# Stick-breaking attention by a scan along the keys, in a one-core Trainium2 kernel

## The chip, the cores and the metric
The kernel runs on one core of a Trainium2 chip. A core has TensorE (matmuls; the profile calls it PE, its weight loads PEld), VectorE (DVE), ScalarE (ACT), GpSimd (POOL) and SyncE (SP, which issues DMAs here). Each engine works through a list of its own in order, and semaphores hold the lists together. The metric is device time in microseconds (us) of one launch; lower is better. A profile is one execution with every instruction recorded.

## The reference, cut to what matters
Two transformer layers in float32 on 1024 tokens of width 1024. The first layer mixes a dilated attention (branch a) and a stick-breaking attention (branch b), then comes a cross-attention and a gated MLP; the second layer is another attention block. The change is in branch b, 8 heads of 64, in blocks of 128 queries:

```python
z = jnp.einsum('bhqd,bshd->bhqs', qblk, kf)          # qf carries 1/sqrt(64)
mask = kpos[None, :] < tq[:, None]                   # strictly causal
log_keep = jnp.where(mask, jax.nn.log_sigmoid(-z), 0.0)
after = lax.cumsum(log_keep, axis=3, reverse=True) - log_keep
a = jnp.where(mask, jnp.exp(jax.nn.log_sigmoid(z) + after), 0.0)
return jnp.einsum('bhqs,bshd->bhqd', a, vf)
```

The weight of key s for query t is sigmoid(z_ts) times the product of (1 - sigmoid(z_tj)) over the keys j between s and t.

## The kernel before
The activations stand transposed, features on the partitions and the 1024 tokens along the columns, split into a high and a low part (`NH`, `NL`); so are the weight tiles (`WH`, `WL`), 128 features each, which SP loads, and GpSimd splits (L1109, L1111) when TensorE is done with the tile before (`tile_done`). A projection (`dense`) is 48 passes of 512 columns (`three`: L753, L754, L755, for 8 chunks and 2 halves) into a PSUM pair of 1024 columns; `pair[0]` and `pair[1]` are four of the eight PSUM banks, `bank[0..3]` the others.

Branch b is the stage `SB`. It follows the dilated attention, which ends with `gather` on VectorE (L1792) out of the two pairs, and is followed by the gate stage, which begins with two projections of the gates. `SB` takes the 8 heads two by two, a loop of two iterations with two head pairs in each (`q`). For each head pair TensorE projects queries, keys and values; ScalarE writes the high parts (L1287, L1293) and VectorE the low parts (L1850, L1855); the values are turned by eight transposes (L2584) and copied to `vS` (L1865).

The attention works on 24 pieces (`sb_units`) of 128 keys on the partitions and up to 512 queries in the columns, from the last keys to the first, in four interleaved chains. Per piece: `scores` on TensorE into a bank (L2538, L2540, the mask in L2543); |z|, exp and log on ScalarE (L1308, L1310, L1312); max(z, 0) plus that on VectorE (L1873), the softplus; its high and low parts (L1834, L1836); then `sums` on TensorE adds, into the same bank, a triangular matrix times both parts (L2553, L2555) and minus the column sums of all later pieces, a fp32 product with the running sum `accS` (L2561), which GpSimd adds up (L1144). ScalarE's exp of the bank gives the weights (L1322), and `products` multiplies them with the values (L2570) into a pair. TensorE's list runs two pieces ahead with scores; a filler of eight matmuls on constants (`busy`, L749) stands in front of the first sums. At the end ScalarE copies the outputs (L1326); later it splits all outputs (L1336, with VectorE at L1881), while TensorE works on the gates.

## Time and profile before

| What | Value |
|---|---|
| Median of 3 runs | 2984.39 us (2982.57 to 2986.64) |
| The profiled execution: span, its only time | 2980.6 us |
| Busy share of the span | PE 96%, DVE 51%, ACT 32%, POOL 27% |
| Stage SB, first projection to first gate projection | 419.96 to 791.27 us |
| Mean granted TensorE clock | 0.986 of full speed |

The span runs from the first to the last instruction; no other time of the profiled execution is given, and the median of the runs lies 3.8 us above it. Busy means that an instruction was being carried out, not that the engine ran at its peak. The granted clock is the share of TensorE's full clock that the chip let through: 1.00 is 2.4 GHz and 0.50 is 1.2 GHz.

### The profile page before, as it was taken

The page shows a single profiled execution, that of the slowest core. Times are in us where ns is not written, and L with a number is a line of the kernel's source. Part 1 is how long each engine was busy: PE and PEld are TensorE (multiplying, and loading weights), DVE is VectorE, ACT ScalarE, POOL GpSimd, SP SyncE. Part 2 cuts the span into 40 slices and gives each one's busy share as a digit, 9 for nine tenths or more (in the row PEclk, how much of TensorE's full clock was granted, in tenths as well). Part 3 has the DMA queues.
Part 4 walks back from the last instruction along what each step waited for, and adds up shares of the span by engine and source line. Part 5 has one row for each costly group of instructions (what it writes and reads, how often), then busy time and mean ns, then how long its engine had stood idle before and what let it go on. Part 6 is the DMA issues. An engine that isn't in the chain of part 4 may idle for free.

```text
span 2980.6 us, 36188 instructions
## 1 busy us (share of the span) xinstructions
PE 2870.9 (96%) x13519; PEld 2235.7 (75%) x13536; DVE 1507.4 (51%) x1789; ACT 947.7 (32%) x1536; POOL 803.3 (27%) x498
## 2 busy tenths in 40 slices
PE   6999999999999999999999999999999999999998
PEld 5888885666577776778888888887787777877766
DVE  6454556644543336454334444333426665377764
ACT  4322226655600003231212211122224444254441
POOL 5312203422333331113332332331121111221225
PEclk8999999999999999999999999999999999999999
DMA  5200100000111111001111111111201001000023
GB/s 191 92 22 22 43 8 15 22 21 19 66 49 47 43 44 36 29 15 57 43 49 49 46 46 49 48 43 43 85 23 37 16 22 26 11 6 6 16 102 118
DMA packets 166337, 128.57 MB, mean 43 GB/s; under 512 B 19264, under 2 KB 150048, under 8 KB 165968
## 3 DMA queue, kind: packets, MB, share of 16 engines
q1 hardware_dynamic: 164816, 118.55, 13.2%
q10 hardware_dynamic: 1408, 8.50, 0.7%
q8 instruction: 72, 1.18, 0.2%
q14 instruction: 41, 0.34, 0.0%
HBM read 114.20 MB, written 12.65 MB: 43 GB/s over the span
## 4 chain that ended last, share of the span: by engine, by line
PE 86%; DVE 7%; ACT 2%; issue 1%; DMA 1%; POOL 1%; SPq 0%; ACTq 0%; DVEq 0%; POOLq 0%
PE ps L753 21%; PE ps L754 20%; PE ps L755 20%; PE ps L2854 2%; PE ps L2570 2%; PE ps L2694 2%; PE ps L2561 2%; PE ps L665 1%; PE ps L2492 1%; PE ps L2553 1%; PE ps L2462 1%; PE ps L2749 1%; DVE max_parts L2116 1%; PE ps L2950 1%; PE ps L2951 1%
## 5 line engine op out<-in xcount | busy, mean ns | idle before, releaser
L753 PE MATMUL ps<-NH,w_high 128*128 128x512 f32 (+2 forms) x1992 | 771.1, 387 | 13.8 <-POOL w_low L1111 8.0
L754 PE MATMUL ps<-NL,w_high 128*128 128x512 f32 (+2 forms) x1992 | 772.8, 388 | 0.0
L755 PE MATMUL ps<-NH,w_low 128*128 128x512 f32 (+2 forms) x1992 | 769.5, 386 | 0.0
L1109 POOL CAST w_high<-w_raw 128x1024 fp32r<-128x1024 f32 x193 | 208.9, 1082 | 1939.3 <-PE ps L755 1166.8
L1111 POOL TENSOR_TENSOR w_low<-w_raw,w_high 128x1024 fp32r<-128x1024 f32 x193 | 481.8, 2496 | 15.5
L753 PEld LDWEIGHTS ps<-NH,w_high 128*128 128x128 f32 x1992 | 376.4, 189 | 101.6 <-issue 10.7
L755 PEld LDWEIGHTS ps<-NH,w_low 128*128 128x128 f32 x1992 | 376.7, 189 | 76.8
L754 PEld LDWEIGHTS ps<-NL,w_high 128*128 128x128 f32 x1992 | 375.8, 189 | 77.3
L858 DVE TENSOR_TENSOR hT<-hT,ps 128x1024 f32<-128x1024 f32 x168 | 205.0, 1221 | 227.5 <-PE ps L755 227.5
L753 PE MATMUL ps<-act_high,w_high 128*128 128x512 f32 x352 | 141.5, 402 | 2.9 <-DVE act_low L1997 2.9
L755 PE MATMUL ps<-act_high,w_low 128*128 128x512 f32 x352 | 139.2, 396 | 0.0
L754 PE MATMUL ps<-act_low,w_high 128*128 128x512 f32 x352 | 138.7, 394 | 0.0
L1420 ACT ACTIVATE sq_x<-ps 128x1024 f32<-128x1024 f32 x22 | 22.6, 1028 | 343.5 <-PE ps L755 343.5
L1144 POOL TENSOR_TENSOR accS<-accS,xS 128x512 f32<-128x512 f32 (+3 forms) x80 | 78.7, 983 | 98.5 <-PE ps L2561 81.0
L2854 PE MATMUL ps<-NH 128*128 128x512 f32 (+9 forms) x224 | 84.3, 376 | 10.3 <-DMA NL<-maxT_low 4.8
L1888 DVE TENSOR_TENSOR gate<-gate,ps 128x1024 f32<-128x1024 f32 x16 | 19.5, 1221 | 141.7 <-PE ps L755 141.7
L2294 DVE TENSOR_TENSOR probs_low<-probs,probs_high 128x512 fp32r<-128x512 f32 (+4 forms) x112 | 72.4, 659 | 31.2 <-ACT probs L1623 29.6
L1981 DVE SCALAR_TENSOR_TENSOR conv_val<-sq_x,vecs,conv_val 128x1023 f32<-128x1023 f32 x11 | 23.2, 2111 | 126.2 <-ACT conv_val L1424 126.2
L1621 ACT ACTIVATE probs_high<-ps 128x512 fp32r<-128x512 f32 (+4 forms) x112 | 56.3, 502 | 92.7 <-PE ps L2854 71.3
L1345 ACT ACTIVATE gate<-ps,vecs 128x1024 f32<-128x1024 f32 x16 | 17.9, 1117 | 202.9 <-PE ps L755 202.9
L2570 PE MATMUL ps<-aS,vS 128*64 128x512 f32 (+3 forms) x192 | 81.2, 511 | 0.0
L2101 DVE TENSOR_TENSOR probs_low<-probs,probs_high 128x512 fp32r<-128x512 f32 (+4 forms) x112 | 63.8, 573 | 33.7 <-ACT probs L1500 32.8
(410 smaller groups left out, 5261.5 us busy)
## 6 DMA issues: line engine op xcount, KB each, us to landing
w_raw<-in_w_in SPq DMA_DIRECT2D x69, 512.0 KB, 3.8
w_raw<-in_w_up SPq DMA_DIRECT2D x44, 512.0 KB, 3.8
w_raw<-in_w_out SPq DMA_DIRECT2D x24, 512.0 KB, 3.4
w_raw<-in_w_down SPq DMA_DIRECT2D x22, 512.0 KB, 3.7
w_raw<-in_w_xkv SPq DMA_DIRECT2D x8, 512.0 KB, 5.6
x_in<-in_x SPq DMA_DIRECT2D x8, 512.0 KB, 9.2
residual_spill<-hT SPq DMA_DIRECT2D x1, 4096.0 KB, 13.6
hT<-residual_spill ACTq DMA_DIRECT2D x1, 4096.0 KB, 13.1
```

The source lines that it names most:

```text
L753: nc.tensor.matmul(o, wh, xh, start=start, stop=False)
L754: nc.tensor.matmul(o, wh, xl, start=False, stop=False)
L755: return nc.tensor.matmul(o, wl, xh, start=False, stop=stop)
L858: nc.vector.tensor_tensor(hT[:, f, :], hT[:, f, :], pair[st.slot(k0 + f)], ALU.add)\
L1109: nc.gpsimd.tensor_copy(WH[slot][:, :], w_raw[slot][:, :]).then_inc(w_high, 1)
L1111: nc.gpsimd.tensor_tensor(WL[slot][:, :], w_raw[slot][:, :], WH[slot][:, :].bitcast(F32), ALU.subtract).then_inc(w_ready, 1)
L1144: nc.gpsimd.tensor_tensor(acc, acc, xS[n % 4][:, c0:HALF], ALU.add).then_inc(s_acc, 1)
L2101: nc.vector.tensor_tensor(PL[n % 4][0:rows, c0:HALF], p32[0:rows, n % 2, c0:HALF], PH[n % 4][0:rows, c0:HALF].bitcast(F32), ALU.subtract)\
L2294: nc.vector.tensor_tensor(PL[n % 4][0:rows, c0:HALF], p32[0:rows, n % 2, c0:HALF], PH[n % 4][0:rows, c0:HALF].bitcast(F32), ALU.subtract)\
L2561: mm = nc.tensor.matmul(o[:, lo:HALF], neg_ones, accS[chain][:, lo:HALF], start=False, stop=True, skip_group_check=True)
L2570: nc.tensor.matmul(pair[SB.slot(J + 4)][r0:r0 + HD, half * HALF + c0:(half + 1) * HALF], vS[:, j, r0:r0 + HD], aS[n % 3][:, c0:HALF], star ...
L2854: mm = nc.tensor.matmul(o, l, r, start=(n == 0), stop=(n == len(parts) - 1 and not more))
```

## The change
The stage is rewritten. A tile is now 128 queries on the partitions and all keys up to theirs along the columns (128 to 1024 of them, aligned to the right end of a PSUM pair), 16 tiles for a head pair in four groups of four: head 0 and 1 over the first half of the queries (512 down to 128 keys), then head 0 and 1 over the second half (1024 down to 640). For each tile TensorE makes the scores, ScalarE writes sigmoid(z) to SBUF and sigmoid(-z) back in place, VectorE scans the latter from the last key to the first with a running product, and multiplies sigmoid(z) with the scan shifted by one. That gives the weights, queries on the partitions. TensorE turns them in 128x128 blocks, a column of blocks at a time (`sb_turn`, two banks); ScalarE, and VectorE for every third, copy them to SBUF (`weights_out`); then `sb_product` multiplies them with the values. Triangular sums, carries, their tiles and constants, the filler and the loop go. GpSimd keeps the split of weight tiles alone. One list, `sb_order`, gives the order on all engines: "d" is a sixteenth of a projection, "s" a tile, "t" a turn, "pv" a product, "vt" the turn of the values, "out" the copy of an output half.

```diff
+SB_TILES, SB_TURNS = 16, 24
+SB_GROUPS = ((0, 0), (1, 0), (0, 1), (1, 1))
+def sb_tile(m):
+    pr, g, x = m // SB_TILES, m % SB_TILES // 4, m % 4
+    h, half = SB_GROUPS[g]
+    return pr, g, h, half, 4 * half + 3 - x
+def sb_turned(u):
+    pr, x = divmod(u, SB_TURNS)
+    g = (x // 4) if x < 8 else 2 + (x - 8) // 8
+    h, half = SB_GROUPS[g]
+    j = 3 - x % 4 if half == 0 else 7 - x % 8
+    return pr, g, h, half, j
+def merged(main, other, skip=0):
+    out, n = [], 0
+    for x, item in enumerate(main):
+        out.append(item)
+        while n < len(other) and (n + 1) * (len(main) - skip) <= (x + 1 - skip) * len(other):
+            out.append(other[n])
+            n += 1
+    return out + other[n:]
+def sb_order():
+    def scores(pr, g):
+        return [("s", SB_TILES * pr + 4 * g + x) for x in range(4)]
+    def turns(pr, g):
+        first = SB_TURNS * pr + (4 * g if g < 2 else 8 * g - 8)
+        us = list(range(first, first + (4 if g < 2 else 8)))
+        out = [("t", us[0])]
+        for x, u in enumerate(us):
+            out += [("t", u + 1)] if u + 1 in us else []
+            out.append(("pv", u))
+        return out + ([("out", pr, g // 2)] if g % 2 else [])
+    def dense(pr, w):
+        return [("d", pr, w, h0, c) for h0 in (0, HALF) for c in range(C)]
     out = []
-    for s in range(8):
-        out.append((0, 1, 7 - s, 0, s))
-        out.append((1, 1, 7 - s, 1, s))
-        if s % 2 == 0:
-            out.append((0, 0, 3 - s // 2, 2, s // 2))
-            out.append((1, 0, 3 - s // 2, 3, s // 2))
-    return out
+    for pr in range(4):
+        out += merged(dense(pr, 0) + dense(pr, 1), turns(pr - 1, 3) if pr else [])
+        out += merged(dense(pr, 2), scores(pr, 0), 6)
+        second = scores(pr, 1)
+        out += second[:2] + [("vt", pr)] + merged(turns(pr, 0), second[2:])
+        out += merged(turns(pr, 1), scores(pr, 2))
+        out += merged(turns(pr, 2), scores(pr, 3))
+    return out + turns(3, 3)
...
-    st_sb = Stage(st_a[1], 2, list("wwwxo") * 2, 48, 6)
+    st_sb = Stage(st_a[1], 1, [], 0, 12)
...
+        sb_values = ps[:, 4:6, :].rearrange("p a b -> p (a b)")
...
+        def weights_out(eng, copy, u):
+            pr, g, h, half, j = sb_turned(u)
+            c0 = max(j - 4 * half, 0) * P
+            eng.wait_ge(s_turn, u + 1)
+            if u >= 4:
+                eng.wait_ge(s_pv, u - 3)
+            copy(aT[u % 4][:, c0:HALF], bank[u % 2][:, c0:HALF]).then_inc(s_at[u % 2], 1)
+        SBO = sb_order()
+        SB_BY_DVE = lambda u: u % 3 == 2
...
-                        if j:
-                            acc = accS[chain][:, c0:HALF]
-                            nc.gpsimd.tensor_tensor(acc, acc, xS[n % 4][:, c0:HALF], ALU.add).then_inc(s_acc, 1)
-                        else:
-                            nc.gpsimd.sem_inc(s_acc, 1)
-            third = MLA.w0 + 2
...
+            for m in range(4 * SB_TILES):
+                pr, g, h, half, t = sb_tile(m)
+                if m % 4 == 0 and g < 3:
+                    one(ahead + 3 * pr + g)
...
+            def sb_query_high(pr):
+                act.wait_ge(tile_done, SB.tile(0, 3 * pr) + 1)
+                if pr:
+                    act.wait_ge(s_score, SB_TILES * pr)
+                for h in range(2):
+                    for o in (0, HD):
+                        nc.scalar.activation(sQ[h][o:o + HD, :], pair[0][HD * h:HD * h + HD, :],
+                                             ACT.Copy, scale=HD ** -0.5).then_inc(s_qkh, 1)
+            def sb_key_high(pr):
+                act.wait_ge(tile_done, SB.tile(0, 3 * pr + 1) + 1)
+                for h in range(2):
+                    nc.scalar.activation(sK[h][0:HD, :], pair[1][HD * h:HD * h + HD, :], ACT.Copy).then_inc(s_qkh, 1)
+                nc.scalar.activation(sKH[:, :], pair[1], ACT.Copy).then_inc(s_qkh, 1)
+            def sb_values_out(pr):
+                act.wait_ge(tile_done, SB.tile(0, 3 * pr + 2) + 1)
+                nc.scalar.activation(yT[:, 2 + pr, :], sb_values, ACT.Copy).then_inc(s_vt, 1)
+            def sb_sigmoids(m):
+                pr, g, h, half, t = sb_tile(m)
+                n = (t + 1) * P
+                z = pair[m % 2][:, T - n:T]
+                act.wait_ge(s_score, m + 1)
+                if pr and m % SB_TILES == 0:
+                    act.wait_ge(s_turn, SB_TURNS * pr)
+                if m % SB_TILES == 12:
+                    act.wait_ge(s_turn, SB_TURNS * pr + 4)
+                nc.scalar.activation(wS[g][t % 4][:, 0:n], z, ACT.Sigmoid).then_inc(s_keep, 1)
+                act.wait_ge(s_keep, 2 * m + 1)
+                nc.scalar.activation(z, z, ACT.Sigmoid, scale=-1.0).then_inc(s_keep, 1)
+            def sb_out(pr, half):
+                act.wait_ge(s_pv, SB_TURNS * pr + (24 if half else 8))
+                nc.scalar.activation(yT[:, 2 + pr, half * HALF:(half + 1) * HALF], bank[2 + half], ACT.Copy).then_inc(s_y, 1)
+            for what in SBO:
+                if what[0] == "d" and what[3:] == (HALF, C - 1):
+                    (sb_query_high, sb_key_high, sb_values_out)[what[2]](what[1])
+                elif what[0] == "s":
+                    sb_sigmoids(what[1])
+                elif what[0] == "t" and not SB_BY_DVE(what[1]):
+                    weights_out(act, nc.scalar.copy, what[1])
+                elif what[0] == "out":
+                    sb_out(*what[1:])
+            act.wait_ge(s_y, 8)
...
-                    for n in range(1, 24 + 1):
-                        if n >= 1:
-                            m = n - 1
-                            c0 = sb_first(m)
-                            dve.wait_ge(s_l, n0 + m + 1)
-                            x = xS[m % 4][:, c0:HALF]
-                            nc.vector.scalar_tensor_tensor(x, bank[SB.bank(U + m)][:, c0:HALF], 0.0, x,
-                                                           ALU.max, ALU.add).then_inc(s_sp, 1)
-                            soft_parts(n0, m)
+            def sb_query_low(pr):
+                dve.wait_ge(s_qkh, 7 * pr + 4)
+                if pr:
+                    dve.wait_ge(s_score, SB_TILES * pr)
+                for h in range(2):
+                    rows = slice(HD * h, HD * h + HD)
+                    r = nc.vector.scalar_tensor_tensor(sQL[h][rows, :], pair[0][rows, :], HD ** -0.5,
+                                                       sQ[h][rows, :].bitcast(F32), ALU.mult, ALU.subtract)
+                r.then_inc(s_low, 1)
+            def sb_key_low(pr):
+                dve.wait_ge(s_qkh, 7 * pr + 7)
+                for h in range(2):
+                    r = nc.vector.tensor_tensor(sK[h][HD:P, :], pair[1][HD * h:HD * h + HD, :],
+                                                sK[h][0:HD, :].bitcast(F32), ALU.subtract)
+                r.then_inc(s_low, 1)
+            def sb_values_taken(pr):
+                dve.wait_ge(s_vturn, pr + 1)
+                if pr:
+                    dve.wait_ge(s_pv, SB_TURNS * pr)
+                nc.vector.tensor_copy(vS[:, :, :].rearrange("p a b -> p (a b)"), turned_v).then_inc(s_low, 1)
+            def sb_scan(m):
+                n = (sb_tile(m)[4] + 1) * P
+                keep = pair[m % 2][:, ::-1][:, 0:n]
+                dve.wait_ge(s_keep, 2 * m + 2)
+                if m >= 2:
+                    dve.wait_ge(s_wt, m - 1)
+                nc.vector.tensor_tensor_scan(kept_on[m % 2][:, ::-1][:, 0:n], keep, ones[:, 0:1].broadcast_to([P, n]),
+                                             1.0, ALU.mult, ALU.mult)\
+                    .then_inc(s_scan, 1)
+            def sb_weights(m):
+                pr, g, h, half, t = sb_tile(m)
+                n = (t + 1) * P
+                dve.wait_ge(s_scan, m + 1)
+                w = wS[g][t % 4][:, 0:n - 1]
+                nc.vector.tensor_tensor(w, w, kept_on[m % 2][:, T - n + 1:T], ALU.mult).then_inc(s_wt, 1)
+            for what in SBO:
+                if what[0] == "d" and what[3:] == (HALF, C - 1):
+                    if what[2] == 0:
+                        sb_query_low(what[1])
+                    elif what[2] == 1:
+                        sb_key_low(what[1])
+                elif what[0] == "vt":
+                    sb_values_taken(what[1])
+                elif what[0] == "s":
+                    sb_scan(what[1])
+                    sb_weights(what[1])
+                elif what[0] == "t" and SB_BY_DVE(what[1]):
+                    weights_out(dve, nc.vector.tensor_copy, what[1])
...
-                    def sums(n):
-                        h, half, j, chain, step = SBU[n]
-                        c0 = (j % 4) * P if j // 4 == half else 0
-                        o = bank[SB.bank(U + n)]
-                        pe.wait_ge(s_lo, n0 + n + 1)
-                        nc.tensor.matmul(o[:, c0:HALF], triR[:, :], spH[n % 3][:, c0:HALF], start=False, stop=False,
-                                         skip_group_check=True)
-                        mm = nc.tensor.matmul(o[:, c0:HALF], triR[:, :], spL[n % 3][:, c0:HALF], start=False,
-                                              stop=not step, skip_group_check=True)
-                        if step:
-                            before = [m for m in range(n) if SBU[m][3] == chain][-1]
-                            lo = c0 + P if j // 4 == half else 0
-                            pe.wait_ge(s_acc, n0 + before + 1)
-                            mm = nc.tensor.matmul(o[:, lo:HALF], neg_ones, accS[chain][:, lo:HALF], start=False,
-                                                  stop=True, skip_group_check=True)
-                        mm.then_inc(s_tri, 1)
...
-                    for n in range(24 + 2):
-                        if n < 22:
-                            scores(n + 2)
-                        if n == 2:
-                            wait_freed(pe, SB, i, J + 3)
-                        if n >= 2:
-                            products(n - 2)
-                        if n == 0:
-                            wait_bank(pe, SB, i, U + 3)
-                            busy(bank[SB.bank(U + 3)], 8)
-                        if n < 24:
-                            sums(n)
+            def sb_dense(pr, w, h0, c):
+                n = 3 * pr + w
+                slot, cs = (SB.w0 + n) % 2, slice(c * P, (c + 1) * P)
+                if h0 == 0 and c == 0:
+                    pe.wait_ge(w_ready, SB.tile(0, n) + 1)
+                    if pr == 0 and w < 2:
+                        wait_pair(pe, SB, 0, w)
+                        wait_pair(pe, SB, 0, 1 - w)
+                    elif w < 2:
+                        pe.wait_ge(s_scan, SB_TILES * pr - 1 + w)
+                    elif pr == 0:
+                        for u in range(4):
+                            wait_bank(pe, SB, 0, u)
+                    else:
+                        for u in range(2):
+                            pe.wait_ge(s_at[u], SB_TURNS // 2 * pr)
+                o = (pair[0], pair[1], sb_values)[w][:, h0:h0 + HALF]
+                mm = three(o, WH[slot][:, cs], WL[slot][:, cs], NH[:, c, h0:h0 + HALF], NL[:, c, h0:h0 + HALF],
+                           c == 0, c == C - 1)
+                if h0 and c == C - 1:
+                    mm.then_inc(tile_done, 1)
+            def sb_scores(m):
+                pr, g, h, half, t = sb_tile(m)
+                o, first = pair[m % 2], T - (t + 1) * P
+                if m % SB_TILES < 2:
+                    pe.wait_ge(s_low, 3 * pr + 2)
+                else:
+                    pe.wait_ge(s_scan, m - 1)
+                qs = slice(t * P, (t + 1) * P)
+                for lo in ((0, HALF) if first < HALF else (HALF,)):
+                    at, end = max(lo, first), lo + HALF
+                    ks = slice(at - first, end - first)
+                    nc.tensor.matmul(o[:, at:end], sQ[h][:, qs], sK[h][:, ks], start=True, stop=False)
+                    mm = nc.tensor.matmul(o[:, at:end], sQL[h][:, qs], sKH[:, ks], start=False, stop=(lo == 0))
+                nc.tensor.matmul(o[:, T - P:T], m_sb, identb, start=False, stop=True).then_inc(s_score, 1)
+            def sb_turn(u):
+                pr, g, h, half, j = sb_turned(u)
+                o = bank[u % 2]
+                last = max(j, 4 * half)
+                pe.wait_ge(s_wt, SB_TILES * pr + 4 * g + (4 * half + 3 - last) + 1)
+                if u >= 2:
+                    pe.wait_ge(s_at[u % 2], u // 2)
+                for t in range(last, 4 * half + 4):
+                    mm = nc.tensor.transpose(o[:, (t % 4) * P:(t % 4 + 1) * P],
+                                             wS[g][t % 4][:, j * P:(j + 1) * P], ident)
+                mm.then_inc(s_turn, 1)
+            def sb_product(u):
+                pr, g, h, half, j = sb_turned(u)
+                c0 = max(j - 4 * half, 0) * P
+                pe.wait_ge(s_at[u % 2], u // 2 + 1)
+                if g in (0, 2) and j == 4 * half + 3:
+                    pe.wait_ge(s_low, 3 * pr + 3)
+                    if pr:
+                        pe.wait_ge(s_y, 2 * pr)
+                r0 = HD * h
+                nc.tensor.matmul(bank[2 + half][r0:r0 + HD, c0:HALF], vS[:, j, r0:r0 + HD], aT[u % 4][:, c0:HALF],
+                                 start=(j == 4 * half + 3), stop=(j == 0), skip_group_check=True).then_inc(s_pv, 1)
+            def sb_values_turn(pr):
+                pe.wait_ge(s_vt, pr + 1)
+                if pr:
+                    pe.wait_ge(s_y, 2 * pr)
+                for t in range(NT):
+                    mm = nc.tensor.transpose(turned_v[:, t * P:(t + 1) * P], yT[:, 2 + pr, t * P:(t + 1) * P], ident)
+                mm.then_inc(s_vturn, 1)
...
+            pe.wait_ge(s_y, 8)
```

## Rows read from the trace of the kernel before

**Rows 1.** The page's busy shares and its chain that ended last, by engine.
```profile
PE 2870.9 (96%) x13519; PEld 2235.7 (75%) x13536; DVE 1507.4 (51%) x1789; ACT 947.7 (32%) x1536; POOL 803.3 (27%) x498
...
PE 86%; DVE 7%; ACT 2%; issue 1%; DMA 1%; POOL 1%; SPq 0%; ACTq 0%; DVEq 0%; POOLq 0%
```

**Rows 2.** Window of one attention: length; busy PE, PEld, DVE, ACT, POOL; clock; DMA.
```profile
547.00:604.90 57.90, 56.38 (x215) 29.22 (x215) 43.73 (x73) 46.49 (x97) 23.09 (x22) 1.00 0.03 10
```

**Rows 3.** Timeline of PE at the stage's borders, and L1794, the release of pairs.
```profile
419.96 0.58 PE L753 MATMUL ps<-NH,w_high 128*128 128x512 f32 x1 [2.35 <-DVEq L1794]
...
791.27 0.50 PE L753 MATMUL ps<-NH,w_high 128*128 128x512 f32 x1
...
L1794 DVEq EVENT_SEMAPHORE  x12: 21/21/21, 213.9 to 424.0; - x12
```

**Rows 4.** Line L1865, copy of the values: ns min/median/max, first and last start.
```profile
L1865 DVE COPY vS<-ps x4: 1224/1225/1226, 457.4 to 734.7; 128x1024 f32<-128x1024 f32 x4
```

**Rows 5.** Timeline of POOL behind two projections: start, us, idle before.
```profile
444.20 1.04 POOL L1109 CAST w_high<-w_raw 128x1024 fp32r<-128x1024 f32 x1 [7.59 <-PE ps L755]
...
455.32 1.04 POOL L1109 CAST w_high<-w_raw 128x1024 fp32r<-128x1024 f32 x1 [7.58 <-PE ps L755]
```

**Rows 6.** Timeline of PE in the attention of two pairs, and the values' transposes.
```profile
657.20 0.48 PE L2538 MATMUL ps<-sb_query_high,sb_key_parts 128*128 128x512 f32 x1
...
657.90 0.86 PE L2570 MATMUL ps<-aS,vS 128*64 128x384 f32 x2
...
733.62 1.09 PE L2584 MATMUL ps<-consts,vtS 128*128 128x128 f32 x8 [0.57 <-ACT vtS L1295]
...
786.97 1.07 PE L2570 MATMUL ps<-aS,vS 128*64 128x512 f32 x2
787.98 0.50 PE L2553 MATMUL ps<-sb_soft_high,neg_tri_r 128*128 128x512 f32 x1
788.32 0.40 PE L2555 MATMUL ps<-sb_soft_low,neg_tri_r 128*128 128x512 f32 x1
788.55 1.02 PE L2561 MATMUL ps<-accS,sums_w 128*128 128x512 f32 x2
789.51 1.83 PE L2570 MATMUL ps<-aS,vS 128*64 128x512 f32 x4
```

**Rows 7.** Line L2584, one transpose: ns min/median/max, first and last start.
```profile
L2584 PE MATMUL ps<-consts,vtS x32: 272/273/329, 456.3 to 734.4; 128*128 128x128 f32 x32
```

**Rows 8.** Single lines of DVE: scan, two plain two-operand lines, a strided one, low parts.
```profile
L2035 DVE TENSOR_TENSOR_SCAN lcs<-one_row,lz x1: 2314/2314/2314, 2216.4 to 2216.4; 8x1040 f32<-8x1040 f32 x1
...
L2032 DVE SCALAR_TENSOR_TENSOR lz<-lz,lx x1: 1230/1230/1230, 2215.1 to 2215.1; 8x1040 f32<-8x1040 f32 x1
...
L1836 DVE TENSOR_TENSOR sb_soft_low<-xS,sb_soft_high x96: 291/691/1620, 459.2 to 785.5; 128x512 fp32r<-128x512 f32 x48, 128x128 fp32r<-128x128 f32 x16, 128x256 fp32r<-128x256 f32 x16, 128x384 fp32r<-128x384 f32 x16
...
L1792 DVE TENSOR_TENSOR hT<-ps,hT x16: 1943/1982/2059, 220.1 to 422.0; 64x1024 f32<-64x1024 f32 x16
...
L1850 DVE SCALAR_TENSOR_TENSOR sb_query_low<-ps,sb_query_high x8: 1216/1222/1230, 437.2 to 715.7; 64x1024 fp32r<-64x1024 f32 x8
```

**Rows 9.** Groups of ACT by shape in one pair's attention, and single lines of ACT.
```profile
L1308 ACT ACTIVATE xS<-ps 128x512 f32<-128x512 f32 x12 | 7.1, 595 | 0.5 <-issue 0.2
...
L1326 ACT ACTIVATE hT<-ps x4: 1026/1027/1029, 514.2 to 791.5; 128x1024 f32 x4
...
L1287 ACT ACTIVATE sb_query_high<-ps x16: 1018/1021/1025, 433.0 to 713.4; 64x1024 fp32r<-64x1024 f32 x16
```

**Rows 10.** Windows behind two gaps of TensorE; columns as in rows 2.
```profile
246.00:250.00 4.00, 4.00 (x11) 3.17 (x12) 3.84 (x3) 0.00 (x0) 0.00 (x0) 0.57 0.01 4
...
1340.00:1344.00 4.00, 4.00 (x19) 3.24 (x18) 3.96 (x3) 3.08 (x3) 3.92 (x2) 1.00 0.45 131
```

**Rows 11.** Timeline of PE at these gaps.
```profile
245.89 0.52 PE L753 MATMUL ps<-NH,w_high 128*128 128x512 f32 x1 [2.43 <-DVEq L1794]
...
1339.66 0.51 PE L753 MATMUL ps<-NH,w_high 128*128 128x512 f32 x1 [2.26 <-POOL w_low L1111]
```

205 lines of the change are left out of this document (32 added, 173 removed).

## The prediction, made blind
> **What bounds the kernel now.** I read the page's busy shares first: TensorE is busy 96% of the span and carries 86% of the chain that ended last [rows 1]. A change in one stage is therefore worth what it adds to or takes from TensorE's list there, plus the waits that it puts in between. The window of one pair's attention in the stick-breaking stage shows TensorE with 1.5 us of holes in 57.9 us; VectorE is busy 43.7 of those and ScalarE 46.5 [rows 2]. The timeline gives the borders: the first projection pass starts at 419.96 us, the first pass of the gate stage at 791.27 us [rows 3], so the stage takes 371.3 us. The copy of the values runs once for each head pair, from 457.4 to 734.7 us [rows 4]: (734.7 - 457.4) / 3 = 92.4 us a pair. Each of the three projections takes 11.12 us, the distance of two GpSimd casts released by their ends [rows 5]; 33.4 us are projection and 59.0 us attention.
>
> **TensorE's prices.** A 512-column pass of the projections is 0.232 us (11.12 / 48). A fp32 product of 512 columns is two passes, some 0.88 us: the carry starts at 788.55 and the next product at 789.51, of which I put 0.08 on the change from a 128-wide to a 64-wide tile; the way back costs more: product at 786.97, next matmul at 787.98, and that one takes 0.34 in place of 0.23 [rows 6]. So 0.3 us for each product that stands between others, and 0.88, 0.67, 0.46, 0.24 us for 512, 384, 256, 128 columns. A score with a mask at 512 columns runs from 657.20 to 657.90, 0.70 us with the change; 0.55, 0.43, 0.33, 0.30 us without, by width. Eight transposes end within 1.09 us though one record lasts 0.27 [rows 6, 7], so they are (1.09 - 0.27) / 7, some 0.115 us, apart. As a test I add up a pair of before: scores 10.2, products 15.9 + 7.2, triangular sums 8.8, carries 12.5, transposes 0.9, filler 1.7 = 57.2 us; measured 59.0. The prices hold to 3%.
>
> **What the change takes from and gives to TensorE.** Sums, carries and filler go: 23.0 us a pair. Products stay: 24 of them, 9,216 columns. Scores are 16 tiles instead of 24 pieces: 2 x (0.55 + 0.43 + 0.33 + 0.30) + 2 x (1.0 + 0.85 + 0.75 + 0.7) = 9.8 us. New are 72 transposes of weights, 8.3 us. The pair's work on TensorE becomes 33.4 + 9.8 + 23.1 + 8.3 + 0.9 = 75.5 us instead of 90.6. If nothing waited, that would be 17 us a pair below 92.4. Were turns as far apart as one record lasts, 72 x (0.27 - 0.115) = 11 us a pair would come on top (rival e). The Trainium skill, in "TensorE: Matmul & The Clock Gate" (Part 4: PE-mode transpose), gives a 128x128 transpose about 275 ns within a kernel and says nothing of an overlap; by it the sum is that of rival e. The record agrees with that length, but eight of them end in 1.09 us, and I go by the row.
>
> **What it gives to VectorE and ScalarE.** A scan of 8x1040 took 2.314 us and a plain two-operand instruction on the same tile 1.23 us [rows 8]: 0.15 us and 2.08 ns a column against 1.04. No scan from PSUM and none backwards is in the trace. Below, a scan can't undercut 1.04 ns. Above, strided two-operand reads took 1.98 us where plain ones take 1.22 [rows 8], a factor of 1.6, so 3.4 ns. I take 2.08, the same operation. The multiplication costs 0.16 + 1.04 ns a column (0.69 us at 512 [rows 8]). A tile of 1024 keys is thus 2.28 + 1.22 us; the four wide tiles of a group need 7.5 + 4.1 = 11.6 us, the four narrow ones 5.4. A sigmoid costs 0.595 us at 512 and 1.03 at 1024 [rows 9], two for each tile; writing back to PSUM is not shown, and I take the price of writing to SBUF. VectorE sums to 2 x 17 us, eight copies (4.5), low parts (4.9) and values (1.2): 44.6 us. ScalarE: 37 to 38 us. Neither exceeds 75 us, so it is the order that decides. TensorE, ScalarE and VectorE walk one list, VectorE multiplies directly behind each scan, and every third copy of turned weights stands in VectorE's queue behind them.
>
> **The walk through one pair,** zero at the end of the values' projection, PSUM holding two tiles. Tile 5 may be scored once tile 3 is scanned, a wait of 1.3 us. ScalarE gives out the values (1.3), then tile 3's sigmoids (1.8), tiles 4 and 5 (2.9, 4.0). VectorE scans and multiplies 4 and 5 until 6.4 and only then copies the turned values, until 7.6. TensorE has turned its first two blocks by 4.2 and its first product waits until 7.65: **3.4 us**. It then turns groups 0 and 1, scores tile 8 until 15.0 and tiles 9 to 11 until 23.6, with short waits (for copies, and for the scans of 8 and 9 before tiles 10 and 11 may use their PSUM: 3.6 us in sum). Tile 8's sigmoids end at 17.3; from there VectorE runs tiles 8 to 11 without a hole until 28.9, and the copy of turn 8 is queued behind: 29.1. TensorE has nothing it may do from 24.1: **5.0 us**. Tile 12 stands behind that product in the list: scored until 31.05, sigmoids until 33.4, scanned and multiplied until 36.95, copy of turn 11 until 37.55; TensorE waits from 34.55: **3.0 us**. The rest is its own work until 46.1.
> Then the next pair's query and key projections with the last group's turns between them: 22.2 + 26 x 0.115 + 5.8 + 8 x 0.3 = 33.4 us. Here the copy of turn 20 stands on VectorE behind the query's low parts, which wait for four ScalarE copies (4.1 us [rows 9]) and take 2.44 us [rows 8]: ready 7.4 us after the first projection, TensorE there after 5.1: **2.3 us**. Values' projection and three scores: 12.4 us. A pair: 46.1 + 33.4 + 2.3 + 12.4 = 94.2 us, against 92.4; the other way round, 75.5 of work and 1.3 + 3.4 + 3.6 + 5.0 + 3.0 + 2.3 = 18.6 of waits.
>
> **Start and end.** Today the first projection waits for one PSUM pair, at 419.96; the change waits for both, and the last release is at 424.0 [rows 3]: 4.1 us. The last pair has no projections to hide its last group: eight turns, copies and products one behind the other, with waits for tile 15's sigmoids and scan, then a copy (0.6 us) that the gate stage now waits for: 14.5 us. Sum: 4.1 + 36.4 (first projections 35.1, as from 419.96 to just ahead of the cast at 455.32 [rows 3, 5], three scores 1.3) + 3 x 94.2 + 46.1 + 14.5 = 383.7 us, against 371.3: **+12.4 us**.
>
> **The clock.** After a gap of 2.43 us the granted clock was 0.57 on average over the next 4 us, most of them at 1.2 GHz; after one of 2.26 us it stayed at 2.4 GHz [rows 10, 11]. Such a stretch of 4 us loses (1 - 0.57) x 4 = 1.7 us. Per pair the walk has three gaps of 3 us or more, and what follows each (the product chain up to tiles 6 and 12, and the last turns) is on the path; I count 1.5 us each, 12 x 1.5 = **+18 us**. Bounds are nothing and, were the clock low through all 46 us, a doubling of the 30 us of TensorE work there, which first fills its 16 us of waits: 14 us a pair. The fillers that kept TensorE occupied are removed and nothing replaces them. The Trainium skill ("TensorE: Matmul & The Clock Gate", Why this matters for your kernels) advises against idle gaps between bursts of matmuls for this reason; the row behind the longer gap agrees.
>
> **At no cost:** GpSimd loses the carries, which TensorE no longer waits for, and keeps the split of the weight tiles, released by the same ends and needed a projection later. It sits idle for 7.6 us ahead of each [rows 5], so a late one has that much to spare. The weight loads on SP keep their order and their tests; one load of constants ahead of the first attention goes. The low parts behind the outputs stay under two gate projections (22 us).
>
> **Rivals.**
> (a) TensorE stays the bound: the scans and copies keep ahead, 75.5 + 1 us a pair: 4.1 + 36.4 + 3 x 76.5 + 28 + 14.5 = 312 us, 59 us less: 2925. It decides if the copies of turns 8 and 11 are ready when TensorE comes, a delay under 1 us instead of 5 and 3. Against it: 11.6 us of VectorE work in a stretch with 7 us of TensorE work. 0.07.
> (b) The scan runs a column in 1.04 ns: 3.5 us off the block, 1.1 off tile 12, 0.9 off the values, some 5 us a pair: 30.4 - 20 = +10, 2995; with no clock loss beside it, -8: 2977. Against it the one scan in the trace. 0.08.
> (c) As walked, but the clock holds: +12.4, 2997. The small gaps in before left it high. 0.17.
> (d) The clock stays low through the attention: 12.4 + 4 x 14 = +68, 3053. 0.08.
> (e) Turns 0.27 us apart: the 26 between the projections cost 4 us more, of the other 46 (7 us) about half is covered by waits: 7 us a pair, +58, 3042. 0.04.
> (f) Backward scan at 3.4 ns: 4.4 us more for the block, 1.3 for tile 12: +53, 3037. 0.06.
>
> **How the numbers follow.** The forecast (0.50): 2980.6 + 12.4 + 18 = 3011 us for the profiled execution; the median of the runs lies 3.8 us above that span, so 2984.4 + 30.4 = 3015. An error of 3 us a pair in the walk is 12 us. The range 2986 to 3048 leaves out (a), the quick end of (b) and (d). Runs of one kernel lie within 4 us of each other; 0.2% (6 us) is about what can be told from no change. Faster: (a), part of (b), the lower tail of (c): 0.13. Same: 0.10. Slower: 0.77.
>
> **What would show it.** Copies of the values 94 to 100 us apart (76: rival a); scans of 1024 columns at 2.28 us (1.2: b; 3.6: f); the copy of turn 8 directly behind tile 11's multiplication, and TensorE idle for 5 us before its product; a granted clock under 0.9 in the attention windows (1.0: c; 0.5 to 0.6: d); the first gate pass at 822 us. The forecast is wrong if VectorE sits idle while tiles 8 to 11 are due.

## The result, and the profile after

The changed kernel takes 3023.9 us (median of 4 runs, 3020.8 to 3023.9) against 2985.2 of the kernel before (4 runs): a ratio of 1.0129, 95% interval 1.0117 to 1.0141. It is 38.7 us slower; the forecast was 30.4 (3015, range 2986 to 3048). The page's busy shares and its chain by engine, as in [rows 1]:

```profile
PE 2844.4 (94%) x13440; PEld 2219.8 (73%) x13440; DVE 1485.7 (49%) x1644; ACT 873.2 (29%) x1348; POOL 723.9 (24%) x418
...
PE 83%; DVE 9%; ACT 3%; issue 3%; DMA 1%; POOL 1%; SPq 0%; DVEq 0%; POOLq 0%; ACTq 0%
```

Every engine is busy for less time, and the kernel takes longer: TensorE's idle time grew from 109.7 us of the span (2980.6 - 2870.9) to 177.7 (3022.1 - 2844.4). The window that [rows 2] shows for one attention, and one over the whole stage, from the first projection pass to the first gate pass (length; busy PE, PEld, DVE, ACT, POOL; clock; DMA):

```profile
547.00:604.90 57.90, 43.23 (x183) 26.68 (x183) 35.75 (x35) 26.55 (x44) 6.91 (x4) 0.85 0.06 18
...
424.14:824.68 400.54, 329.86 (x1344) 201.92 (x1344) 192.48 (x184) 147.99 (x234) 41.30 (x24) 0.90 0.06 16
```

In the first window TensorE idles 14.7 us where it idled 1.5, though 13 us of it are now projections, and no other engine is full. Over the stage it idles 70.7 us (400.54 - 329.86), and it was granted 0.90 of its clock. Who it waited for (engine and line; releaser; us in total, times, longest; the 6.5 us are the wait just ahead of the stage and not part of the 70.7):

```profile
PE ps L2620 <- DVE sb_turned_weights L950: 35.3, 12, 4.7
PE ps L2620 <- issue: 13.3, 3, 4.4
PE ps L2593 <- DVE sb_kept_on L1888: 13.1, 12, 1.1
PE ps L801 <- DVEq L1822: 6.5, 1, 6.5
PE ps L2620 <- DVE vS L1879: 4.5, 1, 4.5
```

Half of the 70.7 us are products (L2620) that wait for VectorE's copies of turned weights (L950). The "issue" row belongs with the one below it: the same wait for the values' copy, in three pairs without a releaser's name and in one with it. The timeline of TensorE in the pair whose projections end at 659.53 us, the waits alone, and the ends of the stage, as in [rows 3]:

```profile
424.14 0.77 PE L801 MATMUL ps<-NH,w_high 128*128 128x512 f32 x1 [6.45 <-DVEq L1822]
...
668.05 0.66 PE L2620 MATMUL ps<-sb_turned_weights,vS 128*64 128x128 f32 x2 [4.43 <-issue]
...
691.14 0.69 PE L2620 MATMUL ps<-sb_turned_weights,vS 128*64 128x128 f32 x2 [4.68 <-DVE sb_turned_weights L950]
...
700.83 1.07 PE L2620 MATMUL ps<-sb_turned_weights,vS 128*64 128x512 f32 x2 [1.76 <-DVE sb_turned_weights L950]
...
824.68 0.50 PE L801 MATMUL ps<-NH,w_high 128*128 128x512 f32 x1 [0.69 <-ACT hT L1352]
```

These are the gaps of the walk: first product (forecast 3.4), turn 8 (5.0), turn 11 (3.0). VectorE's timeline from tile 8 on, around the middle one, shows why:

```profile
679.36 2.29 DVE L1888 TENSOR_TENSOR_SCAN sb_kept_on<-ps,consts 128x1024 f32<-128x1024 f32 x1 [2.88 <-ACT ps L1348]
681.68 1.22 DVE L1898 TENSOR_TENSOR sb_weights<-sb_weights,sb_kept_on 128x1023 f32<-128x1023 f32 x1
...
688.54 1.48 DVE L1888 TENSOR_TENSOR_SCAN sb_kept_on<-ps,consts 128x640 f32<-128x640 f32 x1
690.06 0.82 DVE L1898 TENSOR_TENSOR sb_weights<-sb_weights,sb_kept_on 128x639 f32<-128x639 f32 x1
690.80 0.28 DVE L950 COPY sb_turned_weights<-ps 128x128 f32<-128x128 f32 x1
696.63 2.29 DVE L1888 TENSOR_TENSOR_SCAN sb_kept_on<-ps,consts 128x1024 f32<-128x1024 f32 x1 [5.55 <-ACT ps L1348]
```

VectorE runs tiles 8 to 11 without a hole, and the copy of turn 8 (0.28 us) follows tile 11's multiplication. TensorE waits 4.68 us for it; tile 12 stands behind that product in TensorE's list, so VectorE then idles 5.55 us until tile 12 is scored and through ScalarE. The engines wait for each other in turn; neither is busy throughout. Behind the gaps the clock falls (windows behind the first and the second gap):

```profile
668.00:670.00 2.00, 1.95 (x8) 1.47 (x8) 0.42 (x1) 0.00 (x0) 0.00 (x0) 0.50 0.00 0
670.00:672.00 2.00, 2.00 (x7) 1.01 (x6) 1.15 (x3) 0.75 (x2) 0.00 (x0) 0.50 0.00 0
...
691.00:693.00 2.00, 1.86 (x7) 1.44 (x8) 0.08 (x1) 0.31 (x1) 0.00 (x0) 0.50 0.00 0
693.00:695.00 2.00, 2.00 (x7) 0.98 (x5) 0.00 (x0) 0.64 (x2) 0.00 (x0) 0.50 0.03 8
```

### The profile page after: what moved, and what is told of

It reads as the page before. It is cut to its first block, busy times and chain, and to the rows that moved or that the text cites. A ratio compares the mean times of both kernels' runs of the same rounds, so it can differ in the third digit from the quotient of the medians.

```text
span 3022.1 us, 34578 instructions
## 1 busy us (share of the span) xinstructions
PE 2844.4 (94%) x13440; PEld 2219.8 (73%) x13440; DVE 1485.7 (49%) x1644; ACT 873.2 (29%) x1348; POOL 723.9 (24%) x418
## 4 chain that ended last, share of the span: by engine, by line
PE 83%; DVE 9%; ACT 3%; issue 3%; DMA 1%; POOL 1%; SPq 0%; DVEq 0%; POOLq 0%; ACTq 0%
PE ps L801 21%; PE ps L803 20%; PE ps L802 20%; PE ps L2896 2%; PE ps L2620 2%; PE ps L2736 2%; DVE sb_kept_on L1888 1%; PE ps L713 1%; PE ps L2526 1%; PE ps L2606 1%; PE ps L2496 1%; PE ps L2791 1%; DVE max_parts L2150 1%; PE ps L2992 1%; PE ps L2994 1%
## 5 line engine op out<-in xcount | busy, mean ns | idle before, releaser
L801 PE MATMUL ps<-NH,w_high 128*128 128x512 f32 (+2 forms) x1992 | 778.9, 391 | 19.0 <-DVEq L1822 8.9
L2620 PE MATMUL ps<-sb_turned_weights,vS 128*64 128x128 f32 (+2 forms) x192 | 93.3, 581 | 56.8 <-DVE sb_turned_weights L950 35.3
L1888 DVE TENSOR_TENSOR_SCAN sb_kept_on<-ps,consts 128x512 f32<-128x512 f32 (+3 forms) x64 | 86.6, 1354 | 76.8 <-ACT ps L1348 76.4
L2620 PEld LDWEIGHTS ps<-sb_turned_weights,vS 128*64 128x64 f32 x192 | 21.8, 155 | 83.9 <-DVE sb_turned_weights L950 39.0
L2135 DVE TENSOR_TENSOR probs_low<-probs,probs_high 128x512 fp32r<-128x512 f32 (+4 forms) x112 | 63.9, 573 | 34.3 <-ACT probs L1530 33.3
## 6 DMA issues: line engine op xcount, KB each, us to landing
hT<-residual_spill ACTq DMA_DIRECT2D x1, 4096.0 KB, 14.4
```

The costliest lines, as they stand in the source:

```text
L801: nc.tensor.matmul(o, wh, xh, start=start, stop=False)
L1888: nc.vector.tensor_tensor_scan(kept_on[m % 2][:, ::-1][:, 0:n], keep, ones[:, 0:1].broadcast_to([P, n]), 1.0, ALU.mult, ALU.mult)\
L2135: nc.vector.tensor_tensor(PL[n % 4][0:rows, c0:HALF], p32[0:rows, n % 2, c0:HALF], PH[n % 4][0:rows, c0:HALF].bitcast(F32), ALU.subtract)\
L2620: nc.tensor.matmul(bank[2 + half][r0:r0 + HD, c0:HALF], vS[:, j, r0:r0 + HD], aT[u % 4][:, c0:HALF], start=(j == 4 * half + 3), stop=(j == ...
```

## The experiments

The theory: the extra time is TensorE's waits behind VectorE's queue, plus the 1.2 GHz stretches behind these waits. The rival: VectorE's scans and multiplications as such are too much. Stage is the length from the first projection pass to the first gate pass, idle is that less TensorE's busy time (in e3 the filler counts as busy), clock is the granted clock in it, all from one window of each profile. Ratios are to the kernel before.

| Kernel | Median, us | Ratio, 95% interval | Stage | Idle | Clock |
|---|---|---|---|---|---|
| before | 2984.7 to 2985.5 | 1 | 371.3 | 6.1 | 1.00 |
| changed | 3023.9 | 1.0129 (1.0117 to 1.0141) | 400.5 | 70.7 | 0.90 |
| e1 values' copy earlier | 3007.0 | 1.0079 (1.0062 to 1.0096) | 386.1 | 60.0 | 0.92 |
| e2 copies on ScalarE | 2982.3 | 0.9996 (0.9986 to 1.0005) | 365.2 | 42.8 | 0.94 |
| e3 filler in the gaps | 3005.5 | 1.0082 (1.0065 to 1.0099) | 386.6 | 43.7 | 0.97 |
| e4 start on one pair | 3019.2 | 1.0120 (1.0103 to 1.0137) | 401.0 | 70.7 | 0.90 |
| e5 GpSimd multiplies | 2982.2 | 0.9992 (0.9983 to 1.0002) | 362.9 | 42.6 | 0.95 |
| e6 half scans | 2995.8 | 1.0040 (1.0026 to 1.0054) | 376.5 | 49.5 | 0.92 |
| e7 split later | 3012.8 | 1.0093 (1.0076 to 1.0109) | 393.6 | 67.4 | 0.92 |
| e8 = e1 + e2 + e4 | 2955.7 | 0.9903 (0.9887 to 0.9920) | 341.8 | 30.9 | 0.98 |
| e9 other turns on VectorE | 3019.5 | 1.0121 (1.0104 to 1.0138) | 396.9 | 63.9 | 0.90 |
| e10 = e8 + e5 | 2956.1 | 0.9906 (0.9884 to 0.9927) | 338.7 | 28.1 | 0.98 |

**e1.**
```diff
+                    if what[1] % SB_TILES == 4:
+                        sb_values_taken(what[1] // SB_TILES)
                     sb_scan(what[1])
```


> One edit in the changed kernel: on VectorE alone the copy of the turned values stands ahead of tiles 4 and 5 instead of behind them. Work and instructions are the same. Theory (the order of VectorE's queue sets the time): in the pair that ends its projections at 659.53 us the values' turns end at 663.3, so the copy ends at 664.6 and the first product starts at 664.7 instead of 668.05, 3.3 us earlier; the gap ahead of it falls from 4.43 to about 1.4 us, and the stretch at 1.2 GHz behind it (window 668 to 678 at 0.74, 2.6 us lost) goes with it: 6 us a pair, 24 in all, 3000 us (2996 to 3005). If the clock's stretch costs nothing: 3.3 x 4 = 13 us, 3011. Rival (VectorE's load, or the scan's rate, is what limits, and a move inside its queue changes nothing): 3024, within 4.

The stage is 14.4 us shorter. TensorE's timeline at the first product of the pair whose projections end at 649.34 us, then a window behind it:

```profile
651.53 0.44 PE L2593 MATMUL ps<-sb_key_parts,sb_query_high 128*128 128x384 f32 x1 [1.07 <-DVE sb_kept_on L1888]
...
654.54 0.40 PE L2620 MATMUL ps<-sb_turned_weights,vS 128*64 128x128 f32 x2 [1.12 <-issue]
```
```profile
657.00:661.00 4.00, 3.54 (x10) 1.34 (x8) 2.21 (x5) 0.61 (x2) 0.00 (x0) 0.61 0.00 0
```

The gap is 3.3 us shorter, as worked out, but the clock fell all the same, some 2 us behind the product's start. So the gain expected with the clock (24 us, 3000) failed to come, and the stage's 14.4 us are near the smaller one, 3.3 x 4 = 13 us. The move inside one queue refutes the rival's 3024. Of the 16.9 us in the medians some 3 us lie ahead of the stage, which began at 421.2 instead of 424.1 us.

**e2.**
```diff
-        SB_BY_DVE = lambda u: u % 3 == 2
+        SB_BY_DVE = lambda u: False
```


> One edit in the changed kernel: ScalarE copies all turned weights, VectorE none. Theory: the copies of turns 8, 11 and 20 no longer stand behind scans, multiplications and low parts. In the pair with zero at 659.53 us the copy of turn 8 follows tile 11's sigmoids at 687.6, its product starts at 688.2 instead of 691.1; the later copies need only tiles 8 to 11 (done at 690.6), so TensorE reaches turn 11's product at about 693 instead of 700.8: 7.7 us a pair. Turn 20's wait in the projections (about 2 us) falls to under 1. Less about 1 us for ScalarE's eight more copies: 8 us a pair, 32 in all, 2992 us (2984 to 3002). Rival (VectorE's scans and multiplications themselves hold TensorE, copies or not): only the 4.5 us of copies a pair leave VectorE, at most 10 us in all, 3014 to 3024. Second rival (ScalarE becomes the late one): no gain, 3020 or more, with TensorE waiting for ScalarE's copies.

41.6 us, more than the 32 expected, 35.3 of them in the stage: 27.9 of idle time, the rest in TensorE's busy time (322.4 for 329.9 us), at a clock of 0.94 instead of 0.90. Some 5 us more lie behind the stage, in a stretch that the next section comes to. The product of turn 8 in e2, from TensorE's timeline:

```profile
669.28 0.69 PE L2620 MATMUL ps<-sb_turned_weights,vS 128*64 128x128 f32 x2 [1.16 <-ACT sb_turned_weights L950]
```

1.16 us in place of 4.68; the gap at turn 11 and that at turn 20 in the projections (1.90 in the changed kernel) are gone. ScalarE has room: TensorE's waits for its copies come to 8.0 us in the stage, the longest 1.4.

**e3.**
```diff
                 elif what[0] == "pv":
+                    if what[1] % SB_TURNS == 0:
+                        busy(pair[0][:, 0:HALF], 16)
+                    elif what[1] % SB_TURNS == 8:
+                        busy(bank[3], 18)
                     sb_product(what[1])
```


> The order of the changed kernel stays as it is; matmuls on constants are put into TensorE's gaps, 16 of them (about 3.4 us at 0.215 us each) ahead of each pair's first product (gap of 4.43 us) and 18 (3.9 us) ahead of the product of turn 8 (gap of 4.68 us), into PSUM banks that are free there. They shorten no wait. Theory (the 1.2 GHz stretches behind these gaps are on the path): windows 668 to 678 (0.74) and 691 to 701 (0.70) go to near 1.00; 2.6 us is saved ahead of tile 8, 1 us more ahead of tile 12: 3.6 us a pair, 14 in all, 3010 us (3005 to 3014). Rival (the slow stretches are hidden in the waits that follow): 3024, within 3. If the clock falls with the filler as well, the filler runs at half rate, outlasts the gaps by 2 to 4 us, and the time is 3030 or more.

The stage is 13.9 us shorter, the run 18.4 (for what lies outside the stage no cause is shown). Matmuls on constants, which shorten no wait, bring the 13.9 us by the clock alone (0.97 instead of 0.90). The windows behind the first product and over that of turn 8, in one pair of e3:

```profile
659.00:663.00 4.00, 4.00 (x19) 1.82 (x18) 1.67 (x3) 1.34 (x3) 0.00 (x0) 1.00 0.00 0
...
679.00:683.00 4.00, 3.26 (x17) 2.04 (x18) 0.69 (x2) 1.76 (x3) 0.00 (x0) 1.00 0.00 0
```

**e4.**
```diff
                         wait_pair(pe, SB, 0, w)
-                        wait_pair(pe, SB, 0, 1 - w)
```


> One edit in the changed kernel: the very first projection waits for the release of the one PSUM pair that it writes, not of both. Theory: TensorE starts at 420 instead of 424.1, and the clock behind the gap (window 424 to 428 at 0.58, 1.7 us lost) falls less: 4 to 6 us, 3018 to 3020. Rival (the next wait takes its place, the second pair's release before the key's projection or the query's low parts): 3023 to 3025.

4.7 us, as expected: the stage has its length and begins at 419.8 instead of 424.1.

**e5.** In `sb_weights` the multiplication goes to GpSimd's program, behind the weight splits of the same tile.
```diff
-                nc.vector.tensor_tensor(w, w, kept_on[m % 2][:, T - n + 1:T], ALU.mult).then_inc(s_wt, 1)
+                nc.gpsimd.tensor_tensor(w, w, kept_on[m % 2][:, T - n + 1:T], ALU.mult).then_inc(s_wt, 1)
```


> One edit in the changed kernel: GpSimd multiplies (behind each scan, in the list's order, with its weight splits where they were), VectorE only scans. Prices: GpSimd's two-operand instruction of 128x1024 took 2.41 us in the changed kernel, VectorE's 1.22; VectorE's 128x128 scan took 0.42 us also beside GpSimd's subtraction. Theory (VectorE's queue is late): the copy of turn 8 stands behind scans alone, the scan of tile 11 waits for tile 9's multiplication; it ends 8.3 us after tile 8's sigmoids instead of 11.5; the copy of the values comes 1.7 us earlier, turn 11 about 1: 5 to 6 us a pair, 3003 us (2995 to 3012). Rival (GpSimd's multiplication at half the rate becomes what TensorE waits for, its turns behind splits and multiplications): 3025 to 3045, with TensorE's waits ahead of the turns put down to GpSimd.

41.7 us, twice what I expected. GpSimd's slower multiplication is hardly waited for. Its widest form in the groups by line (busy, mean ns; idle ahead and whom for):

```profile
L1192 POOL TENSOR_TENSOR sb_weights<-sb_weights,sb_kept_on 128x1023 f32<-128x1023 f32 x8 | 16.0, 1996 | 32.1 <-DVE sb_kept_on L1892 32.1
```

The gaps at the first product and at turn 8 fall to 2.04 and 2.05 us. My sum had no term for what shorter gaps give back in clock (0.95 over the stage instead of 0.90), nor for earlier tiles behind them. Here copies still stand on VectorE, but behind less work; so this run alone can't tell order from load. The multiplications also no longer run beside GpSimd's weight splits, which e7 prices.

**e6.**
```diff
+                n //= 2
                 nc.vector.tensor_tensor_scan(kept_on[m % 2][:, ::-1][:, 0:n], keep[:, 0:n],
```


> Leaves work out: each scan runs over only the half of the columns next to the tile's own queries; the other half of its output keeps a constant that is written once ahead of the stage. Scans of 1024 columns take 1.22 instead of 2.29 us. It prices a scan at half the duration, my rival (b), which I had put at 5 us a pair. Theory: 0.9 us off the way to the values' copy, 3.5 off the block of tiles 8 to 11, 1.1 off tile 12: 5 us a pair, 3000 to 3005 us. Rival (order alone decides, VectorE's duration hardly): 3019 to 3024. If the gaps become short enough to keep the clock too: 2990.

28.1 us, 24.0 in the stage: 6 us a pair. The price of rival (b) was 5. The rival here, that order alone decides, is refuted: with every copy in its old place TensorE's waits for VectorE's copies of turned weights fall from 35.3 to 24.8 us. How long a copy waits follows from its place in the queue and from how long the work ahead of it takes.

```profile
PE ps L2623 <- DVE sb_turned_weights L950: 24.8, 12, 3.2
```

**e7.**
```diff
                 if m % 4 == 0 and g < 3:
+                    if g == 2:
+                        pool.wait_ge(s_wt, SB_TILES * (pr + 1))
                     one(ahead + 3 * pr + g)
```


> One edit in the changed kernel: GpSimd's third split of a weight tile for each pair waits until tile 15's weights are done, instead of starting at the end of the values' projection. In the changed kernel tile 2's multiplication (128x255) took 1.31 us and tile 3's (128x127) 1.80 beside that split, against 0.42 and 0.29 for the same shapes in tiles 6 and 7. Theory (the split holds those two multiplications back): they take 0.42 and 0.29, the first product starts 1 us earlier after the end of the projection (gap 4.43 to about 3.4), 4 us in all, 3020. Rival (another cause, such as the clock or the freshness of their operands): both durations and the time as they were, 3024. If the later split holds something else back: 3026 or more.

GpSimd's and VectorE's timeline in the changed kernel, then VectorE's in e7:

```profile
659.82 1.04 POOL L1163 CAST w_high<-w_raw 128x1024 fp32r<-128x1024 f32 x1 [9.03 <-issue]
660.94 2.41 POOL L1165 TENSOR_TENSOR w_low<-w_raw,w_high 128x1024 fp32r<-128x1024 f32 x1
```
```profile
659.83 1.31 DVE L1898 TENSOR_TENSOR sb_weights<-sb_weights,sb_kept_on 128x255 f32<-128x255 f32 x1
661.25 0.42 DVE L1888 TENSOR_TENSOR_SCAN sb_kept_on<-ps,consts 128x128 f32<-128x128 f32 x1
661.70 1.80 DVE L1898 TENSOR_TENSOR sb_weights<-sb_weights,sb_kept_on 128x127 f32<-128x127 f32 x1
```
```profile
651.57 0.42 DVE L1900 TENSOR_TENSOR sb_weights<-sb_weights,sb_kept_on 128x255 f32<-128x255 f32 x1
...
653.45 0.29 DVE L1900 TENSOR_TENSOR sb_weights<-sb_weights,sb_kept_on 128x127 f32<-128x127 f32 x1
```

Both multiplications end just behind GpSimd's instruction beside them (661.14 behind 660.86, 663.50 behind 663.35) and are short without it; the scan, with one operand in PSUM, is not held. The Trainium skill ("SBUF — State Buffer", Who interferes with whom) describes a port pair that one of VectorE and GpSimd holds for its whole instruction, the other blocked; the trace agrees. The gap at the first product falls to 3.38 us, the walk's 3.4:

```profile
658.75 0.66 PE L2622 MATMUL ps<-sb_turned_weights,vS 128*64 128x128 f32 x2 [3.38 <-issue]
```

The run gains 11.1 us where 4 were expected (the profiled execution, the slowest of its four, 8.0), 7.0 of them in the stage: 3.3 of idle time (67.4 for 70.7), the rest in TensorE's busy time (326.2 for 329.9 us), the same work at 0.92 of the clock instead of 0.90.

**e8,** the edits of e1, e2 and e4.

> Three edits together: the values' copy ahead of tiles 4 and 5 on VectorE (3.2 us a pair by its trace), all copies of turned weights on ScalarE (3024 to 2982), the first projection waiting for one PSUM pair (4.7 us). Theory (separate waits of TensorE, each on its own stretch of the list): they add up, 2982 - 13 - 5 = 2964 (2958 to 2972), faster than the kernel before. Rival (they share a wait, VectorE's or ScalarE's load takes over): 2975 to 2982.

They add up and more: the stage is 58.7 us shorter than in the changed kernel, against 14.4 + 35.3 for e1 and e2. The waits add up (39.8 us less idle time for 10.7 + 27.9); the surplus is TensorE's busy time, 310.9 us for 329.9, as the clock holds too (0.98). With 2955.7 us the sum of 2964 was too careful. This version is 1% faster than the kernel before.

**e9.**
```diff
-        SB_BY_DVE = lambda u: u % 3 == 2
+        SB_BY_DVE = lambda u: u % 3 == 1
```


> One edit in the changed kernel: VectorE copies as many turned weights as before, 8 for each pair, but turns 1, 4, 7, 10, 13, 16, 19 and 22 instead of 2, 5, 8, 11, 14, 17, 20 and 23. The load of both engines stays. Theory (which copies stand behind VectorE's scans decides): the copies of turns 8, 11 and 20 are ScalarE's and come as early as where ScalarE copies all; the copy of turn 10 now stands behind tile 11's multiplication, but its product stands behind turn 11, which needs that tile too, so it costs under 1 us: 2982 to 2992, near the 2982 of ScalarE copying all. Rival (VectorE's load counts, not the order): 3018 to 3024.

A miss: 3019.5, the rival's number. I had looked at turns 8, 11 and 20 and overlooked others that now stand on VectorE. TensorE's waits in that kernel, turn 4, turn 7 and turn 13:

```profile
671.15 0.43 PE L2620 MATMUL ps<-sb_turned_weights,vS 128*64 128x128 f32 x2 [1.31 <-DVE sb_turned_weights L950]
...
682.18 1.97 PE L2620 MATMUL ps<-sb_turned_weights,vS 128*64 128x512 f32 x2 [3.88 <-DVE sb_turned_weights L950]
...
700.61 1.07 PE L2620 MATMUL ps<-sb_turned_weights,vS 128*64 128x512 f32 x2 [1.77 <-DVE sb_turned_weights L950]
```

The copy of turn 7 stands behind tiles 8 and 9. The waits still go to copies behind scans; between these two choices it doesn't matter which third of the copies VectorE has. That is an account after the fact: the time alone fits the rival, load, as well.

**e10,** e8 with e5's edit.

> The version with three edits (values' copy earlier, ScalarE's copies, one PSUM pair at the start; 2956 us), and GpSimd multiplies in place of VectorE. The multiplication on GpSimd alone took the changed kernel from 3024 to 2982. Theory (both edits remove the same waits, those of copies queued behind VectorE's work): the gains do not add; what is left for this edit are the waits of under 1.2 us for scans, against GpSimd's slower instruction (2.0 us at 1023 columns beside 1.22): 2956, within 8. Rival (VectorE's work as such is late, whatever stands in its queue): the gains add up, 2956 - 42 = 2914 (2905 to 2930).

The gains do not add: with no copy of turned weights behind VectorE's work, the multiplications leave VectorE (busy for 179.8 us of the stage in e8, 123.6 in e10) and the time stays at 2956. So the load as such does not come on top of the queued copies. (All 42 us of the rival could hardly have come: TensorE idles only 30.9 us of e8's stage.) That a lighter VectorE is worth nothing is not shown: part of what its shorter queue gives, GpSimd's slower multiplication takes back. TensorE's waits for scans and for multiplications in the stage, in e8 and then in e10:

```profile
PE ps L2592 <- DVE sb_kept_on L1888: 13.9, 16, 1.2
...
PE ps L2605 <- DVE sb_weights L1898: 3.2, 5, 0.7
```
```profile
PE ps L2587 <- DVE sb_kept_on L1892: 9.3, 12, 1.1
...
PE ps L2600 <- POOL sb_weights L1192: 7.9, 9, 1.2
```

**e11,** e8 with e7's edit, the values' turns ahead of tile 5 in the list, and the first gate projection ahead of the last turns.
```diff
-        out += second[:2] + [("vt", pr)] + merged(turns(pr, 0), second[2:])
+        out += second[:1] + [("vt", pr)] + second[1:2] + merged(turns(pr, 0), second[2:])
...
-    return out + turns(3, 3)
+    return out + [("gate",)] + turns(3, 3)
```


> The version with three edits, and three more: the third weight split behind tile 15 (1 us a pair by its gap), the turns of the values ahead of tile 5 in the list (the first product then waits for ScalarE's copy, 4.2 us behind the projection instead of 5.2), and the first gate projection between the last scores and the last pair's turns, where TensorE waited 1.4 + 0.7 + 0.7 us. Theory: 4 x (1 + 1) + 3 = 11 us below 2956, 2945 (2940 to 2951). Rival (the split or the earlier turns delay something else, and the small waits move on): 2952 to 2960.

2952.9 us, ratio 0.9893 (0.9876 to 0.9909): above the 2945 expected, inside the rival's range, and not told apart from e8. Less the gate projection of 11.1 us that now lies in it, the stage is 336.6 us, 5 shorter than e8's; what follows the stage is 4 us longer.

## Why the prediction was right, and where its sizes were off

- **Prices.** The scan of 1024 columns took 2.29 us (2.28 forecast), the multiplication 1.22 (1.22). VectorE is busy 45.7 us a pair (44.6 forecast, in which the four narrow tiles were put at 5.4 us; their own prices make 5.2), ScalarE 36.7 (37 to 38). TensorE's 75.5 us a pair show where the clock holds: between two copies of the values in e8 it is busy 76.4 us at a clock of 1.00:

```profile
457.54:541.12 83.58, 76.44 (x338) 47.11 (x336) 41.53 (x39) 40.07 (x67) 10.33 (x6) 1.00 0.07 20
```

- **A pair.** The copies of the values lie 98.9 us apart (467.7 to 764.3 us, three distances), inside the 94 to 100 named; 94.2 for the walk and 4.5 for three clock stretches make 98.7. That these agree to 0.2 us is in part luck: over the three distances TensorE idles 17.0 us a pair where the walk had 18.6 of waits, and is busy 81.8 where 75.5 + 4.5 make 80.0; the two misses cancel. Inside a pair: first product 4.43 instead of 3.4 us, through GpSimd's split, which I had put down as free (e7); turn 8 4.68 for 5.0; turn 11 1.8 to 2.9 for 3.0; turn 20 1.90 for 2.3.
- **Start and end.** 4.2 us for 4.1; from tile 15's scores (808.9) to the gate pass 15.8 for 14.5.
- **Clock.** Forecast +18; e3 gives back 13.9 us in the stage, with the clock still at 0.97. By e8's pair above the clock cost some 5.4 us a pair (81.8 - 76.4), 4.5 forecast. Count and size of the stretches were wrong in opposite ways, so the sum came out better than they did: the stretch behind turn 11's gap is short or missing, the others lose 2.6 to 3 us of full clock (windows 668 to 678 us at 0.74, 691 to 701 at 0.70) where I had 1.5 of time.
- **What the sum lacked.** The gate pass comes 33.4 us later (824.7; 822 forecast, 3 us less), but the profiled span is 41.5 longer: 8.1 us lie behind the stage, where nothing is changed. (The medians lie 38.7 apart, as that of the kernel before is 4.6 us above its profiled span, that of the changed kernel 1.8.) Some 5 of the 8.1 are a longer stretch of TensorE at 1.2 GHz at the border to the cross-attention; the other 3 stay open. The same stretch of code, 348 to 376 us behind the gate pass, before and after:

```profile
1139.27:1167.27 28.00, 27.09 (x156) 22.64 (x156) 16.87 (x16) 11.09 (x11) 3.39 (x2) 0.88 0.07 19
```
```profile
1172.68:1200.68 28.00, 26.66 (x132) 22.99 (x131) 11.22 (x11) 8.35 (x9) 3.38 (x2) 0.70 0.06 20
```

(0.88 - 0.70) x 28 = 5.0 us of full clock. e1, e3 to e7 and e9 show the long stretch too, e2 and e8 the short one, e10 and e11 something between. What decides it stays open; that it goes with the change is not shown.

Of the rivals, (a), (b) and (e) fall by the trace (pairs 98.9 us apart, scans at 2.29 us, three transposes within 0.50 us), (f) by the scan's price. (c) and (d) bracket the clock: it is neither held nor low throughout. The transposes of (e), from TensorE's timeline:

```profile
674.59 0.50 PE L2606 MATMUL ps<-consts,sb_weights 128*128 128x128 f32 x3
```

## What to carry to other kernels

A small copy that another engine waits for doesn't belong into the queue of an engine that works in long blocks (here 11.5 us for tiles 8 to 11): moved to an engine with room, 4 us of copies a pair ((192.5 - 176.4) / 4, VectorE's busy time in the changed kernel and in e2) brought 8.8 (35.3 / 4). Look for the pair of engines that wait for each other in turn. There both an earlier short instruction and a shorter long one help: in the stage, moving the copies of turned weights brought 35.3 us, halving the scans 24.0 (e6), moving the values' copy 14.4 (e1). Once the order was right, handing the "late" engine's work to a slower one brought 3 us in the stage and nothing in the run (e10). Price the clock behind new gaps: of the 29.2 us by which the stage grew (400.5 for 371.3), matmuls on constants in the gaps gave back 13.9 (e3).
